# Two layers of a hybrid SSD/attention block: SSD and MLA head work placed between pieces of the projections that surround it

**Trace summary.** The page is one execution under the profiler, slowest core; times in us unless marked ns, Lnnn a source line. Parts: engine busy times, 40 slices in busy tenths (PEclk is TensorE's granted clock), DMA queues, the critical chain, the costliest instruction groups (busy, mean ns, idle before and its releaser), DMA issues.

```text
span 3851.7 us, 42109 instructions
## 1 busy us (share of the span) xinstructions
PE 3573.0 (93%) x18030; PEld 3010.6 (78%) x18030; DVE 2083.8 (54%) x2106; ACT 1684.4 (44%) x1879; POOL 19.4 (1%) x35
## 2 busy tenths in 40 slices
PE   6997899999899986997999999999779799999999
PEld 5887678878777775786888888887658688888887
DVE  4467556544555644545555555575355555555454
ACT  4433454345445344454443434444444454344343
POOL 0000000000000000000000000000000000000000
PEclk9998999999999997999999999999889899999999
DMA  6543454544454432343555555554215345555554
GB/s 218 186 147 127 139 182 170 176 168 164 165 181 159 169 120 79 122 169 114 186 187 195 186 186 189 190 174 169 74 67 206 120 155 188 193 186 186 197 186 153
DMA packets 88267, 628.71 MB, mean 163 GB/s; under 512 B 10001, under 2 KB 10257, under 8 KB 13201
## 3 DMA queue, kind: packets, MB, share of 16 engines
q1 hardware_dynamic: 85104, 611.75, 45.3%
q0 software_dynamic: 2976, 14.27, 1.1%
HBM read 623.88 MB, written 2.10 MB: 163 GB/s over the span
## 4 chain that ended last, share of the span: by engine, by line
PE 81%; DVE 10%; ACT 5%; issue 2%; DMA 1%; DVEq 1%; SPq 0%; POOL 0%; ACTq 0%; PEldq 0%
PE G L486 22%; PE G L478 14%; PE G L480 14%; PE G L479 14%; PE G L487 11%; DVE w_lo L406 3%; ACT w_hi L398 3%; DVE arena L686 1%; PE M L737 1%; PE M L739 1%; ACT arena L991 1%; PE M L1053 1%; ACT M L774 1%; DMA w_raw<-in_s_hgrn 0%; PE M L1100 0%
## 5 line engine op out<-in xcount | busy, mean ns | idle before, releaser
L406 DVE TENSOR_TENSOR w_lo<-w_raw,w_hi 128x2048 fp32r<-128x2048 f32 (+1 forms) x585 | 1329.0, 2272 | 1476.8 <-ACT w_hi L398 1476.5
L398 ACT ACTIVATE w_hi<-w_raw 128x2048 fp32r<-128x2048 f32 (+1 forms) x585 | 1111.2, 1900 | 1877.5 <-PE G L480 1026.9
L486 PE MATMUL G<-x_halves,w_hi 128*128 128x512 f32 (+1 forms) x3744 | 1334.1, 401 | 41.8 <-DVE w_lo L406 34.0
L487 PE MATMUL G<-x_halves,w_lo 128*128 128x256 f32 (+1 forms) x3744 | 1055.0, 282 | 0.0
L486 PEld LDWEIGHTS G<-x_halves,w_hi 128*128 128x128 f32 (+1 forms) x3744 | 707.5, 189 | 219.4 <-issue 19.8
L478 PE MATMUL G<-w_hi,y_halves 128*128 128x512 f32 x1792 | 708.0, 395 | 46.2 <-DVE w_lo L406 20.8
L487 PEld LDWEIGHTS G<-x_halves,w_lo 128*128 128x128 f32 (+1 forms) x3744 | 711.2, 190 | 0.2
L479 PE MATMUL G<-w_lo,y_halves 128*128 128x512 f32 x1792 | 701.5, 391 | 0.0
L480 PE MATMUL G<-w_hi,y_halves 128*128 128x512 f32 x1792 | 701.4, 391 | 0.0
L478 PEld LDWEIGHTS G<-w_hi,y_halves 128*128 128x128 f32 x1792 | 339.0, 189 | 122.1 <-issue 33.0
L480 PEld LDWEIGHTS G<-w_hi,y_halves 128*128 128x128 f32 x1792 | 338.8, 189 | 71.7
(11 more groups left out here) (364 smaller groups left out, 2228.9 us busy)
## 6 DMA issues: line engine op xcount, KB each, us to landing
w_raw<-in_s_up SPq DMA_DIRECT2D x176, 1024.0 KB, 4.8
w_raw<-in_s_down SPq DMA_DIRECT2D x88, 1024.0 KB, 4.8
w_raw<-in_s_ssd SPq DMA_DIRECT2D x40, 1024.0 KB, 4.8
w_raw<-in_s_hgrn SPq DMA_DIRECT2D x32, 1024.0 KB, 4.8
w_raw<-in_s_gate SPq DMA_DIRECT2D x32, 1024.0 KB, 4.8
w_raw<-in_s_mlstm SPq DMA_DIRECT2D x32, 1024.0 KB, 4.8
w_raw<-in_s_mlstm_gate SPq DMA_DIRECT2D x32, 1024.0 KB, 4.8
w_raw<-in_s_out SPq DMA_DIRECT2D x32, 1024.0 KB, 4.8
```

The lines of the kernel that those rows point to most:

```text
L398: act.activation(whi[p % 2][:, 0:n_], raw[p % RAW][:, 0:n_], ACT.Copy).then_inc(S("hi_ready"), 1)
L406: dve.tensor_tensor(wlo[p % 2][:, 0:n_], raw[p % RAW][:, 0:n_], whi[p % 2][:, 0:n_].bitcast(F32), ALU.subtract).then_inc(S("lo_ready"), 1)
L486: pe.matmul(o, hi[:, k, f], x2, start=first, stop=False, skip_group_check=True)
L487: mm = pe.matmul(o[:, 0:T], lo[:, k, f], x2[:, 0:T], start=False, stop=last, skip_group_check=True)
```

**Old kernel.**

- time, median of 3 (lowest to highest): 3860.52 us (3855.91 to 3860.54)
- profiled execution: its own time / its span: 3853.48 us / 3851.7 us
- PE busy (matmul): 3573.0 us, 93% of the span
- PE busy (weight load): 3010.6 us, 78%
- DVE busy: 2083.8 us, 54%
- ACT busy: 1684.4 us, 44%
- HBM read: 623.88 MB, 163 GB/s over the span
- granted TensorE clock, mean: 0.966 of full

**Task.**

```python
for l in range(DEPTH):
    h = rms_norm(x, attn_norm_g[l])
    proj = h @ w_in[l]                       # 2048 x 3664: z, xbc, dt, q_a, kv_a, k_rope
    y_ssd = ssd_mixer(proj[..., :c0], proj[..., c0:c1], proj[..., c1:c2], ...)
    y_mla = mla_mixer(proj[..., c2:c3], proj[..., c3:c4], proj[..., c4:], cos, sin, ...)
    mixed = jnp.concatenate([y_ssd, y_mla], axis=-1) @ w_out[l]
    x = x + mixed
    ...                                      # cross attention over mem, then SwiGLU

def ssd_mixer(z, xbc, dt_raw, ...):
    xbc = jax.nn.silu(causal_depthwise_conv(xbc, conv_w, conv_b))
    xs, b_in, c_in = ...                     # 16 heads of 64, 2 groups, state 128
    dt = jax.nn.softplus(dt_raw + dt_bias)
    a = dt * -jnp.exp(a_log)
    y = ssd_scan(xs * dt[..., None], a, b_in, c_in) + xs * d_skip
    y = y * jax.nn.silu(z)
    return rms_norm(y, norm_g)               # per group of 512

def mla_mixer(q_a, kv_a, k_rope, cos, sin, ...):
    q = rms_norm(q_a, q_a_norm_g) @ w_q_b    # 512 -> 8 heads of 192
    kv = rms_norm(kv_a, kv_a_norm_g) @ w_kv_b  # 512 -> 8 heads of 128 (k) + 128 (v)
    k = concat(k_nope, k_rope of all heads)
    q, k = rms_norm(q, q_norm_g), rms_norm(k, k_norm_g)
    q, k = rope(last 64 of q), rope(last 64 of k)
    return causal_block_attention(q, k, v, 192 ** -0.5)
```

**Change tried.** In the two layers of the second block three of four handovers go, and no stage holds the heads alone. The order of the stream becomes `ssd` (now ending with q_a and kv_a in mode fm), `qk` (q and the k halves of w_kv_b), `z`, `va` (the v halves), `out_a` (the rows of w_out that take the SSD result, in eight chunks of 256 columns, one PSUM bank each) and `out_b` (the rows that take the MLA result). The pieces of a layer count from 0: `ssd` has pieces 0 to 20, `qk` 21 to 25, `z` 26 to 33, `va` 34 and 35, `out_a` 36 to 43, `out_b` 44 to 51. SSD steps stand behind pieces 14 to 26, the gating and the group norm of SSD behind 28 to 35, the preparation of q and k behind 24 to 33, the eleven steps of the MLA heads behind 34 to 44. q_a and kv_a go into their projections without the root of their norm, which is applied later as a scale of each token. SSD makes its result with features on partitions, so it is gated and normed there and is not turned any more. The diff, cut to its core:

```diff
-        names += [f"ssd_heads{l}", f"qb{l}", f"mla{l}", f"xatt{l}"]
+        names.append(f"xatt{l}")
...
         s[f"ssd{l}"] = (deep("w_in_2", l, 1024, 1536) + [Cut("w_in_2", l, [(3600, 64), (2560, 16)], 0, KT, KT)]
-                        + wide("w_in_2", l, 2576, 1024))
-        s[f"ssd_gate{l}"] = wide("w_in_2", l, 0, 1024)
-        s[f"qb{l}"] = wide("w_q_b_2", l, 0, 1536, 0, 4) + wide("w_kv_b_2", l, 0, 2048, 0, 4)
-        s[f"out{l}"] = wide("w_out_2", l, 0, D)
+                        + deep("w_in_2", l, 2576, 1024))
+        s[f"qk{l}"] = wide("w_q_b_2", l, 0, 1536, 0, 4) + [
+            Cut("w_kv_b_2", l, [(256 * h, P) for h in range(4 * j, 4 * j + 4)], 0, 4, 4) for j in range(2)]
+        s[f"z{l}"] = deep("w_in_2", l, 0, 1024)
+        s[f"va{l}"] = [Cut("w_kv_b_2", l, [(256 * h + P, P) for h in range(4 * j, 4 * j + 4)], 0, 4, 4) for j in range(2)]
+        s[f"out_a{l}"] = deep("w_out_2", l, 0, D, 0, 8)
+        s[f"out_b{l}"] = wide("w_out_2", l, 0, D, 8, 8)
...
-                 *[("tm", "x", 0, "act", (ACT.Copy, sd["tail"], j)) for j in range(2)])
-            plan(f"ssd_gate{l}", *[("tm", "x", 0, "act", (ACT.Silu, sd["zg"], j)) for j in range(2)])
-            plan(f"qb{l}", *[("tm", "x", 0, "act", (ACT.Copy, la["q"], j)) for j in range(3)],
-                 *[("tm", "x", 4, "act", (ACT.Copy, la["kv"], j)) for j in range(4)])
-            plan(f"out{l}", *columns("y", "rescol"))
+                 *[("fm", "x", 0, "lora", j) for j in range(4)])
+            plan(f"qk{l}", *[("tm", "y", 8, "act", (ACT.Copy, la["q"], j)) for j in range(3)],
+                 *[("tm", "y", 12, "act", (ACT.Copy, la["k"], j)) for j in range(2)])
+            plan(f"z{l}", *[("fm", "x", 0, "zgate", j) for j in range(4)])
+            plan(f"va{l}", *[("tm", "y", 12, "act", (ACT.Copy, la["v"], j)) for j in range(2)])
+            plan(f"out_a{l}", *[("tm1", "y", 0, "rescol", j) for j in range(8)])
+            plan(f"out_b{l}", *columns("y", "rescol", 8))
...
+            plans[f"qk{l}"][0].need = {0: ("lora_lo", 4 * l + 2)}
+            plans[f"qk{l}"][3].need = {0: ("lora_lo", 4 * l + 4)}
+            plans[f"out_a{l}"][0].need = {0: ("ssd_out", 2 * l + 1), 4: ("ssd_out", 2 * l + 2)}
+            plans[f"out_b{l}"][0].need = {0: ("att_out", 12 * l + 4), 4: ("att_out", 12 * l + 6), 6: ("att_out", 12 * l + 8)}
...
+                        if c.mode == "tm1":
+                            ah, al = halves[c.src]
+                            kw = dict(skip_group_check=True)
+                            for t in range(NT):
+                                tok = slice(t * P, t * P + P)
+                                o = base[:, t, :]
+                                pe.matmul(o, ah[:, kk, tok], hi[:, k, :], start=first and t == 0, stop=False, **kw)
+                                pe.matmul(o, ah[:, kk, tok], lo[:, k, :], start=False, stop=False, **kw)
+                                mm = pe.matmul(o, al[:, kk, tok], hi[:, k, :], start=False, stop=last, **kw)
...
+        def layer_at(eng, l, idx, step):
+
+            at_piece(eng, first_piece[f"ssd{l}"] + idx, step)
...
+            def pair(k):
+                if k >= 2:
+                    pe.wait_ge(S("sd_yout"), 8 * l + k - 1)
+                if k == 5:
+                    pe.wait_ge(S("lora_colsread"), l + 1)
+                for h in (2 * k, 2 * k + 1):
+                    pe.wait_ge(S("sd_w"), 16 * l + h + 1)
+                    ww, o = w[h % 2], M[:, 2 + k % 2, T * (h % 2):T * (h % 2) + T]
+                    x_ = lambda s: xdt[:, s, P * k:P * k + P]
+                    pe.matmul(o, x_(0), ww[:, 0:T], start=True, stop=False, skip_group_check=True)
+                    mm = pe.matmul(o[:, P:T], x_(1), ww[:, T:T + P], start=False, stop=True, skip_group_check=True)
+                mm.then_inc(S("sd_y"), 1)
+                if k < 7:
+                    first(2 * k + 2)
+                    first(2 * k + 3)
+
...
+            def square_sums(j):
+
+                bank = M[:, 2 + j // 2, 0:T]
+                if j == 0:
+                    pe.wait_ge(S("sd_yout"), 8 * l + 8)
+                pe.wait_ge(S("z_squared"), 4 * l + j + 1)
+                for b in range(2):
+                    mm = pe.matmul(bank, one[:, 0:1].to_broadcast([P, P]), z_sq[:, b, :], start=j % 2 == 0 and b == 0,
+                                   stop=j % 2 == 1 and b == 1, skip_group_check=True)
+                mm.then_inc(S("z_summed"), 1)
+
+            layer_at(pe, l, 13, lambda: rows_turn_pe(pe, 80))
+            layer_at(pe, l, 14, turn_xs)
+            layer_at(pe, l, 16, scores)
+            layer_at(pe, l, 17, columns_out)
+            layer_at(pe, l, 18, start)
+            for k in range(8):
+                layer_at(pe, l, 19 + k, lambda k=k: pair(k))
+            layer_at(pe, l, 23, lora_columns)
+            for j in range(4):
+                layer_at(pe, l, 28 + 2 * j, lambda j=j: square_sums(j))
...
+            def step(s):
+                if s == 0:
+                    pe.wait_ge(S("la_ready"), l + 1)
+                    pe.wait_ge(S("la_k"), l + 1)
+                    pe.wait_ge(S("sd_exp"), 16 * l + 16)
                 if s < 8:
                     load(s)
                 if 0 <= s - 1 < 8:
+                    if s - 1 < 2:
+                        pe.wait_ge(S("z_root"), 2 * l + s)
                     att_scores_pe(pe, s - 1, q, k, True, rope)
+                if 0 <= s - 3 < 8:
+                    att_values_pe(pe, s - 3, la["pt"], v, True, l)
                 if 0 <= s - 2 < 8:
-                    att_turn_pe(pe, s - 2, la["p"], True)
-                if 0 <= s - 3 < 8:
-                    att_values_pe(pe, s - 3, la["pt"], v, True)
-            att_close_pe(pe)
-            pe.wait_ge(S("la_loaded"), n(pe, "la_loaded", 2))
+                    if s == 2:
+                        c = plans[f"va{l}"][1]
+                        pe.wait_ge(S(f"set_free{c.slot}"), c.c // 2 + 1)
+                    att_turn_pe(pe, s - 2, la["p"], True, l)
+
+            def close():
+                att_close_pe(pe, 1)
+                pe.wait_ge(S("la_loaded"), n(pe, "la_loaded", 2))
+
+            for s in range(11):
+                layer_at(pe, l, 34 + s, lambda s=s: step(s))
...
+            def exps(k):
+                if k == 0:
+                    act.wait_ge(S("sd_nacs"), l + 1)
+                for h in (2 * k, 2 * k + 1):
+                    act.wait_ge(S("sd_decay"), 16 * l + h + 1)
+                    if k:
+                        act.wait_ge(S("sd_y"), 8 * l + k)
+                    w = sd["w"][h % 2]
+                    act.activation(w[:, 0:T], M[:, h % 2, 0:T], ACT.Exp, bias=acs_t[:, 0, h:h + 1])
+                    act.activation(w[:, T:T + P], M[:, h % 2, T:T + P], ACT.Exp, bias=acs_t[:, 1, h:h + 1]
+                                   ).then_inc(S("sd_exp"), 1)
+
...
+            def z_gate(j):
+                act.wait_ge(S("fm_scaled"), plans[f"z{l}"][j].f)
+                act.activation(z_in[j % 2], z_in[j % 2], ACT.Silu).then_inc(S("z_silu"), 1)
+                act.wait_ge(S("z_times"), 4 * l + j + 1)
+                if j:
+                    act.wait_ge(S("z_summed"), 4 * l + j)
+                act.activation(z_sq, sd["xbc"][:, 2 * j:2 * j + 2, :], ACT.Square).then_inc(S("z_squared"), 1)
+
+            def z_roots(g):
+                act.wait_ge(S("z_summed"), 4 * l + 2 * g + 2)
+                act.activation(z_row[g], M[:, 2 + g, 0:T], ACT.Sqrt, bias=epst[:, 0:1], scale=1.0 / 512
+                               ).then_inc(S("z_root"), 1)
+
+            def z_high(g):
+                act.wait_ge(S("z_normed"), 2 * l + g + 1)
+                for b in range(4 * g, 4 * g + 4):
+                    ins = act.activation(yh[:, b, :], sd["xbc"][:, b, :], ACT.Copy, scale=pc(f"ssd{l}", b))
+                ins.then_inc(S("ssd_hi"), 1)
+
...
-            for h in range(16):
-                if h == 8:
-                    ssd_group_out(dve, 0)
-                dve.wait_ge(S("sd_exp"), n(dve, "sd_exp"))
-                w = sd["w"][h % 2]
-                dve.tensor_tensor(w, w, sd["cb"][h // 8], ALU.mult).then_inc(S("sd_w"), 1)
-                if h % 2:
-                    yield
-            ssd_group_out(dve, 1)
...
-        def ssd_close_dve(dve, l):
-            all_out(dve, f"qb{l}")
-            dve.wait_ge(S("sd_yout"), n(dve, "sd_yout", 2))
-            for t in range(NT):
-                y = sd["y"][:, t, :]
-                link(dve, dve.tensor_tensor(y, y, sd["zg"][:, t, :], ALU.mult))
-            dve.drain().then_inc(S("sd_ydone"), 1)
-            dve.wait_ge(S("rms_ready"), n(dve, "rms_ready"))
-            link(dve, dve.reciprocal(rstd[:, 0:4], t0[:, 0:4]))
+            xbc = sd["xbc"]
...
+            def pair(k):
+                dve.wait_ge(S("sd_y"), 8 * l + k + 1)
+                for i in range(2):
+                    rows_ = slice(64 * i, 64 * i + 64)
+                    x_ = xbc[rows_, k, :]
```

(236 more changed lines are left out.)

469 lines of the change are left out of this document (221 added, 248 removed).

**Outcome.** Change in run time: -1.4%.

| | before | changed |
|---|---|---|
| median of 4 (lowest to highest) | 3860.53 us (3855.91 to 3860.54) | 3805.98 us (3803.57 to 3810.34) |
| span of the profiled execution | 3851.7 us | 3803.8 us |

The changed kernel takes 0.9861 of the time (95% interval 0.9848 to 0.9875): 54.5 us faster. The forecast was 108 us.

A forecast was written before the change was run, and what follows sets the result against it. It took TensorE streaming weights as the bound, broken by drained phases. Idle 100, clock 22 and turns 16 gave 138 us gross, less 30 of costs, net 108: 3752 us, between 3712 and 3795.

The forecast's parts named there:

- the drained phases: SSD close (20.39 us busy in 40, clock 0.74) and MLA heads (36.70 in 40, clock 0.84), drains the change removes.
- the turns and the SSD matmuls: SSD result made transposed: 64 turning instructions a layer go, 16 us in all; SSD matmuls stay but at full clock.
- new sums: New TensorE matmuls for the sums of squares, estimated to cost 4 us a layer.
- short waits and narrower output matmuls: Short waits between pieces and narrower output matmuls, estimated to cost 6 us a layer.
- full clock: Matmuls of SSD and heads stay on TensorE's path but run at full clock: about 11 us a layer, 22 gained.
- existing decay steps: Between 2680 and 2720 us decay steps run between projection pieces with no idle time, taken as showing that interleaving works.
- 50 of idle time: TensorE idle in each layer's 220 us stretch (47.9 and 52.4 us), counted as 100 us gained in all.
- 11 against them: Costs a layer: 5 us for the out projection's residual turns, 6 for short waits and narrower output matmuls.
- the tighter residual turns: Out projection's residual turns now have eight pieces instead of sixteen, estimated to cost 5 us a layer.
- The way to slower: Head and SSD in-order chains over PE, ACT and DVE stall some 31 pieces a layer by 4 us: 3970 us; slower 0.03.

**Why the gain was right in direction and half the forecast in size.**

**Right: the drained phases held the time.** The forecast read 48 to 52 us of TensorE idle a layer and a clock of 0.74 to 0.84 where the SSD result was normed and turned and where the heads ran alone. The waits there (20.5 us for the prepared q and k, 10.1 and 6.3 for the scales of the turns) are gone from the trace. The runs that undid one part show how much two of the parts give: with the eleven head steps put together again the kernel took 3845.5 us instead of 3806.0, with the eight SSD pair steps together 3829.9 us. No run put the norms, the turns or the preparation of q and k back, so their share is read from the waits that went.

**Right: the turns and the SSD matmuls.** The turning instructions fell from 256 to 128, and TensorE's work other than projections fell in the first layer from 85.3 to 68.8 us (each matmul counted to the start of the next, from the same piece of the stream to the cross-attention norm). That is 16.5 us, where the forecast had 15 as clock and turns less new sums.

**Wrong: 6 us a layer for short waits and narrower output matmuls, and full clock.** This is the term that failed, and the main cause of the missing half: the new waits alone were 29.9 us a layer, 24.9 of them in the z stage. The forecast saw the existing decay steps run between pieces without a pause and took that for all new steps. The z stage, where the gate z of the SSD result is projected and applied, broke it. TensorE's fixed order asks for the squares of a z chunk one piece (5.7 us) after the chunk ends. Their chain has three steps on ScalarE (copy, Silu, Square) and three on VectorE (add, scale, product), with weight splits and steps of q and k ahead of them in the order of each engine and a table load before the Silu of the first and the third chunk, and takes 11.2 us for the first chunk. So TensorE stood four times a layer, 24.9 us in all, and fell to its lower clock level each time (granted clock 0.50 behind each pause): the stage ran at 0.85 and its sums took 634 ns a matmul against 379. The Trainium skill, in "ScalarE activation tables: per-element evaluation and per-set limits", states one table load of 1283 ns between functions of different sets; the trace agrees with 1.28 us.

The test is direct: with only the four sums on TensorE moved one piece later, the waits in front of them fell from 24.9 to 0.7 us in the first layer, the clock of the stage rose to 0.97, and the kernel took 3748.8 us, 57.1 us less. That is 106.5 us under the kernel before, measured beside it, where 108 were predicted for the change itself. So the other terms held as a sum, though not one by one: in the first layer of that run, between the same two points as above, idle time fell by 41.5 us (54.7 to 13.2) and other matmuls by 20.0 (85.3 to 65.3), and the projections grew by 8.6 (257.2 to 265.8). The forecast had 50 of idle time, 15 of other matmuls, and 11 against them. That these errors cancel is luck. The Trainium skill, in "TensorE: Matmul & The Clock Gate", part 1, has the clock follow how busy the array has been; by that rule the lower clock is a second price of a pause, and the trace agrees (0.85 with four pauses of 5.7 to 7.4 us, 0.97 without them, with the same matmuls).

**Missed, small: the projections themselves.** The output projection waits 5.0 us a layer for the gated SSD result, and its pieces with 256-column matmuls take 5.83 us (from TensorE's timeline) against 5.57 for those of 512 columns, 2 us a layer for eight. The sixteen pieces of z, q_a and kv_a, which now have the weights stationary, take 5.7 to 5.8 us where the clock is full, against 5.5 to 5.6 before: some 4 us a layer, by estimate from these lengths, that the forecast has in no term. The 5 us set aside for the tighter residual turns were not needed: from 1600 to 1660 us, in the second half of the output projection of the changed kernel, TensorE was busy for 58.66 of 60 us.

**The way to slower** was in-order chains that stall every one of 31 pieces by 4 us. It came true in the z stage for four of them, by 5.7 to 7.4 us each.

**A reading of mine that fell on the way:** I had put the interleaving of the heads at 5 to 12 us a layer, since the heads alone were 43 us before. With the head steps put together again the kernel lost 19.8 us a layer (21 by the ratios to the kernel before): 11.8 for pauses and the clock inside them, and about 5 because head steps fill a wait of the chain beside them. The remaining 3 us are near the 2.7 us by which the projection pieces took longer in the first layer (270.6 instead of 267.9 us).

**What to carry to other kernels.**

A step moved between pieces of a stream is free only if its inputs are ready when the stream's fixed order reaches it. For every such step add up the chain behind it, with what stands ahead of it in each engine's own order, and compare that with the pieces between. Here a slack of one piece (5.7 us) against a chain of 11.2 us took back half of the gain, and one index cured it. Price a pause on TensorE at more than its length, and count that moved work also fills waits of other chains.

**What the runs showed of the hardware.**

The pauses cost more than their length. In the changed kernel's z stage, four pauses of 5.7 to 7.4 us in 89 us brought the granted clock to 0.85; the two projection pieces between two pauses took 6.7 us each on average, and 5.8 us each in the run with the sums one piece later, where the clock was 0.97. Net of the waits that came and went, 5.7 us of the 28.1 us that this run won in the first layer are left for the clock, beside 22.4 us of standing.
